# Starting the second mixer's output projection inside the recurrence's tail

**Profiler page.** How to read it: one execution, slowest core, us unless ns; L and a number is a source line. 1 busy time by engine, 2 the same in 40 slices (tenths; PEclk the granted TensorE clock), 3 DMA queues, 4 the chain that set the end, 5 groups by cost and what they waited for, 6 DMA issues and landing times.

```text
span 1998.6 us, 43869 instructions
## 1 busy us (share of the span) xinstructions
PE 1884.6 (94%) x18252; PEld 1730.5 (87%) x18252; DVE 1061.9 (53%) x1864; ACT 768.8 (38%) x1216; POOL 598.1 (30%) x327
## 2 busy tenths in 40 slices
PE   6899899999999998999998998989799999999996
PEld 3765699999999998878877887878699999999996
DVE  4497755442144547947566666666455443144423
ACT  4111335552155435237454232323144553145521
POOL 2300153444244445211111111111044444344442
PEclk8999899999999999899998999999899999999998
DMA  8666332222122221120110000000022222122221
GB/s 346 269 263 231 133 131 80 74 81 73 67 73 73 89 69 42 51 75 33 43 60 2 3 3 3 3 3 3 7 74 74 73 73 87 61 74 73 81 77 62
DMA packets 35344, 159.67 MB, mean 80 GB/s; under 512 B 3936, under 2 KB 4448, under 8 KB 28560
## 3 DMA queue, kind: packets, MB, share of 16 engines
q1 hardware_dynamic: 32832, 152.02, 20.9%
q10 hardware_dynamic: 1872, 3.61, 0.5%
q0 software_dynamic: 512, 2.13, 0.3%
HBM read 154.73 MB, written 3.01 MB: 79 GB/s over the span
## 4 chain that ended last, share of the span: by engine, by line
PE 83%; DVE 7%; ACT 3%; issue 3%; POOL 2%; DMA 2%; SPq 0%; DVEq 0%; PEldq 0%; POOLq 0%; ACTq 0%; PEld 0%
PE ps L220 18%; PE ps L222 18%; PE ps L221 18%; PE ps L1931 10%; PE ps L1970 2%; PE ps L706 2%; PE ps L696 2%; PE ps L1910 2%; PE ps L366 2%; DMA arena<-in_mod_w 2%; PE ps L1506 1%; PE ps L1227 1%; PE ps L1508 1%; PE ps L1507 1%; PE ps L2054 1%
## 5 line engine op out<-in xcount | busy, mean ns | idle before, releaser
L259 POOL TENSOR_TENSOR w_lo<-wslot,w_hi 128x1024 fp32r<-128x1024 f32 x130 | 319.7, 2460 | 690.5 <-ACT w_hi L254 690.5
L220 PE MATMUL ps<-xa_hi,w_hi 128*128 128x322 f32 (+1 forms) x1440 | 446.1, 310 | 0.0
L222 PE MATMUL ps<-xa_hi,w_lo 128*128 128x322 f32 (+1 forms) x1440 | 446.0, 310 | 0.0
L221 PE MATMUL ps<-xa_lo,w_hi 128*128 128x322 f32 (+1 forms) x1440 | 444.9, 309 | 0.0
L220 PEld LDWEIGHTS ps<-xa_hi,w_hi 128*128 128x128 f32 x1440 | 271.8, 189 | 0.2
L254 ACT ACTIVATE w_hi<-wslot 128x1024 fp32r<-128x1024 f32 x130 | 138.1, 1062 | 347.2 <-PE ps L222 289.8
L221 PEld LDWEIGHTS ps<-xa_lo,w_hi 128*128 128x128 f32 x1440 | 271.3, 188 | 0.2
L222 PEld LDWEIGHTS ps<-xa_hi,w_lo 128*128 128x128 f32 x1440 | 271.2, 188 | 0.0
L1931 PE MATMUL ps<-arena 64*64 64x64 f32 (+2 forms) x5760 | 243.3, 238 | 15.0 <-DVE arena L2238 12.6
L1931 PEld LDWEIGHTS ps<-arena 64*64 64x64 f32 x5760 | 214.5, 136 | 31.4 <-DVE arena L2238 16.7
L220 PE MATMUL ps<-hid_hi,d_hi 128*128 128x320 f32 x704 | 218.0, 310 | 3.9 <-POOL hid_lo L1106 3.9
(11 more groups left out here) (214 smaller groups left out, 3315.8 us busy)
## 6 DMA issues: line engine op xcount, KB each, us to landing
arena<-in_mod_w SPq DMA_DIRECT2D x48, 1024.0 KB, 7.1
wslot<-in_ffn_up SPq DMA_DIRECT2D x88, 512.0 KB, 3.5
wslot<-in_ffn_down SPq DMA_DIRECT2D x32, 704.0 KB, 4.0
wslot<-in_cd_w SPq DMA_DIRECT2D x22, 512.0 KB, 3.5
wslot<-in_w_out SPq DMA_DIRECT2D x16, 512.0 KB, 3.5
wslot<-in_ab_w SPq DMA_DIRECT2D x12, 512.0 KB, 8.1
x<-in_x_fm SPq DMA_DIRECT2D x2, 1280.0 KB, 7.3
out_y<-arena ACTq DMA_DIRECT2D x8, 320.0 KB, 2.4
```

Source lines behind the costliest of these rows:

```text
L220: nc.tensor.matmul(out, wh[:, m], hi[:, kk, t], start=(kk == 0), stop=False)
L221: nc.tensor.matmul(out, wh[:, m], lo[:, kk, t], start=False, stop=False)
L222: last = nc.tensor.matmul(out, wl[:, m], hi[:, kk, t], start=False, stop=(kk == k_all - 1))
L259: pool.tensor_tensor(wl[:, :], wslot[:, s, 0:tile_cols[base]], wh[:, :], ALU.subtract).then_inc(lo_ready, 1)
```

**Starting point.**

| what | value |
|---|---|
| time, median of 3 runs (lowest, highest) | 1999.63 us (1998.32, 2001.02) |
| profiled execution, its time and its span | 2000.47 us, 1998.6 us |
| TensorE matmul busy | 1884.6 us (94%) |
| VectorE busy | 1061.9 us (53%) |
| ScalarE busy | 768.8 us (38%) |
| GpSimd busy | 598.1 us (30%) |
| share of TensorE in the chain that ended last | 83% |

**Reference program.**

```python
y = y_f + y_b
yc = y - jnp.mean(y, -1, keepdims=True)
yn = yc * lax.rsqrt(jnp.mean(yc * yc, -1, keepdims=True) + GN_EPS)
yn = yn.reshape(bsz, n, C_DIM) * ln_g.astype(f32) + ln_b.astype(f32)
bonus = jnp.sum(r * (kd_f + kd_b) * r_k.astype(f32), -1, keepdims=True) * v
out = (yn + bonus.reshape(bsz, n, C_DIM)) * g.astype(f32)
...
out = jnp.concatenate([yc, yd], -1) @ w_out
...
xc = xc + mc[2] * oc
xl = xl + ml[2] * ol
```

**Patch.** The split parts of the mixer's result get other addresses, over matrices of the recurrence that are dead by then. The gate between the recurrence and the output product goes. The product takes its chunks in another order, attention first and the last pair of heads last (the rows of the weight matrix are turned to match, on the host). ScalarE splits the two first weight tiles and 7 of the 8 chunks as soon as the last unit's matrices are read; GpSimd, no longer VectorE, takes the low parts of those 7 after the first weight tile's low part, and takes that of the second weight tile only when the last chunk is final. The gate values of the last pair are computed ahead of the recurrence's last outputs and copied out by ScalarE. The last pair's affine, bonus and gate are rearranged: two operations are made before the reciprocal (bonus plus ln_b, times gate; y times ln_g, times gate), and after it only a multiplication by the reciprocal root and an addition. The last chunk is split by ScalarE and VectorE.

```diff
--- before.py
+++ after.py
@@ -319,7 +319,7 @@
         h_hi, h_lo = parts("h_hi", 5120, KD, T), parts("h_lo", 31360, KD, T)
         h1_hi, h1_lo = parts("h1_hi", 16640, KD, T), parts("h1_lo", 21760, KD, T)
         y_hi, y_lo = parts("y_hi", 0, KD, T), parts("y_lo", 10256, KD, T)
-        y1_hi, y1_lo = parts("y1_hi", 10256, KD, T), parts("y1_lo", 15376, KD, T)
+        y1_hi, y1_lo = parts("y1_hi", 15360, KD, T), parts("y1_lo", 20480, KD, T)
 
 
         MOD_TILES = 24
@@ -564,9 +564,14 @@
             before = (KD - BY_POOL) * (layer + 1) + KD * layer
             return lambda kk: pe.wait_ge(src_lo["dve"], before + kk + 1)
 
-        def source_hi(act, a, hi, ks):
-            for k in ks:
-                nc.scalar.activation(hi[:, k, :], a[:, k, :], ACT.Copy).then_inc(src_hi, 1)
+        def chunk_of_y1(pe):
+
+            def chunk(kk):
+                if kk < KD - 1:
+                    pe.wait_ge(src_lo["pool"], 2 * BY_POOL + kk + 1)
+                else:
+                    pe.wait_ge(src_lo["dve"], 2 * (KD - BY_POOL) + KD + 1)
+            return chunk
 
         def source_lo(eng, who, turn, a, hi, lo, ks):
 
@@ -1793,7 +1798,7 @@
                 at_position[entry[key][3]] = entry[key]
 
             todo = [(-1, [("decay", "act", 2), ("rate", "act", 2)])] + [(n, unit_entries(n)) for n in range(len(UNITS))]
-            todo += [(END, [("mean", "dve", 2), ("var", "act", 2), ("gate", "dve", 2)])]
+            todo += [(END, [("gate", "act", 2), ("mean", "dve", 2), ("var", "act", 2)])]
             for n, names in todo:
                 for name, who, banks in names:
                     for g in range(banks):
@@ -2076,6 +2081,8 @@
             need((LAST, "RM", 2))
             for r in range(ROUNDS):
                 chain(LAST, r)
+            for g in range(2):
+                round_of((END, "gate", g), scan_w[:, HP - 1, 2 * P:3 * P], lg)
             outputs(LAST)
             wait(y_read, len(UNITS))
             for g in range(2):
@@ -2083,8 +2090,9 @@
             wait(tail_sq, HP)
             for g in range(2):
                 round_of((END, "var", g), head_ones, rkv[:, HP - 1, :])
-            for g in range(2):
-                round_of((END, "gate", g), scan_w[:, HP - 1, 2 * P:3 * P], lg)
+
+            wait(emptied["act"], entry[END, "var", 1][2])
+            wait(emptied["dve"], entry[END, "mean", 1][2])
 
         def take_act(wait, key, out, src, f=ACT.Copy, **how):
             wait(filled, entry[key][0] + 1)
@@ -2165,8 +2173,23 @@
 
             for n in range(len(UNITS)):
                 unit(n)
+
+            wait(emptied["dve"], entry[LAST, "RM", 2][2])
+            tile_hi(act, cd["out"], 0, 0)
+            tile_hi(act, cd["out"], 0, 1)
+            for n in range(KD - 1):
+                nc.scalar.activation(y1_hi[:, n, :], ycat1[:, Y1_OF[n], :], ACT.Copy).then_inc(src_hi, 1)
+            for g in range(2):
+                take_bank((END, "gate", g), half(last_gate, g), half_bank((END, "gate", g)))
             tail_square(END, HP - 1)
             tail_root(END)
+            act.wait_ge(last_y, 1)
+            nc.scalar.activation(y1_hi[:, KD - 1, :], ycat1[:, Y1_OF[KD - 1], :], ACT.Copy).then_inc(src_hi, 1)
+
+
+        Y1_OF = (4, 5, 6, 7, 0, 1, 2, 3)
+        last_gate = rkv[:, 0, :]
+        last_y = sem("last_y")
 
         class UnitStart:
 
@@ -2383,12 +2406,21 @@
                 chain(LAST, r)
             y_add(LAST)
             tail_mean(END, HP - 1)
+
+            y, bonus = ycat1[:, HP - 1, :], rkv[:, KA + HP - 1, :]
+            wait(emptied["act"], entry[END, "gate", 1][2])
+            wait(emptied["dve"], entry[LAST, "bonus", 1][2])
+            wait(emptied["dve"], entry[END, "mean", 1][2])
+            st(nc.vector.scalar_tensor_tensor(out=bonus, in0=bonus, scalar=pcol("ln_b", HP - 1), in1=last_gate, op0=ALU.add, op1=ALU.mult))
+            st.wait()
+            st(nc.vector.scalar_tensor_tensor(out=last_gate, in0=y, scalar=pcol("ln_g", HP - 1), in1=last_gate, op0=ALU.mult, op1=ALU.mult))
             for part in range(4):
                 tail_root(END, part)
-            tail_norm(END, HP - 1)
-            tail_affine(HP - 1)
-            tail_add(HP - 1)
-            tail_gate(END, HP - 1)
+            st.wait()
+            wait(tail_sq, HP)
+            st(nc.vector.tensor_tensor(y, last_gate, rs[:, :], ALU.mult))
+            st.wait()
+            nc.vector.tensor_tensor(y, y, bonus, ALU.add).then_inc(last_y, 1)
 
         def scan_pool(pool, st):
             wait = Waits(pool)
@@ -2422,7 +2454,14 @@
                     key_matrix(n + 1)
             wait(step_read, STEPS_READ * len(UNITS))
             pool.dma_start(io["new_state"], fins).then_inc(fin_out, 16)
+            tile_lo(pool, cd["out"], 0, 0)
+            for n in range(KD - 1):
+                pool.wait_ge(src_hi, 3 * KD + n + 1)
+                pool.tensor_tensor(y1_lo[:, n, :], ycat1[:, Y1_OF[n], :], y1_hi[:, n, :], ALU.subtract).then_inc(src_lo["pool"], 1)
             pool.wait_ge(fin_out, 16)
+
+            pool.wait_ge(last_y, 1)
+            tile_lo(pool, cd["out"], 0, 1)
 
 
         def pass_gate(eng, n):
@@ -2495,10 +2534,9 @@
             cd_pe(pe)
             attn_pe(pe)
             scan_pe(pe)
+            last_product_pe(pe, cd["out"], KD, y1_hi, y1_lo, 2, chunk_of_y1(pe), with_sum=False)
+            ffn_pe(pe, 1)
             pass_gate(pe, 1)
-            last_product_pe(pe, cd["out"], KD, y1_hi, y1_lo, 2, chunk_of_ycat(pe, 1), with_sum=False)
-            ffn_pe(pe, 1)
-            pass_gate(pe, 2)
 
         @block.scalar
         def _(act):
@@ -2524,10 +2562,6 @@
             cd_act(act)
             attn_act(act)
             scan_act(act)
-            pass_gate(act, 1)
-            tile_hi(act, cd["out"], 0, 0)
-            source_hi(act, ycat1, y1_hi, range(KD))
-            tile_hi(act, cd["out"], 0, 1)
             act.wait_ge(mod_done, 12)
 
             def square_and_xa(i, s):
@@ -2537,7 +2571,7 @@
             parts_act(act, cd["out"], KD, then=ffn[1, 0, "up"], use=square_and_xa)
             root_act(act, 4, KD, 0)
             ffn_act(act, st, 1)
-            pass_gate(act, 2)
+            pass_gate(act, 1)
             root_act(act, 5, KD, 0)
             for k in range(KD):
                 act.wait_ge(y_out, k + 1)
@@ -2565,15 +2599,16 @@
             cd_dve(dve, st)
             attn_dve(dve, st)
             scan_dve(dve, st)
-            pass_gate(dve, 1)
-            source_lo(dve, "dve", 3 * KD, ycat1, y1_hi, y1_lo, range(KD))
+            dve.wait_ge(src_hi, 4 * KD)
+            nc.vector.tensor_tensor(y1_lo[:, KD - 1, :], ycat1[:, Y1_OF[KD - 1], :], y1_hi[:, KD - 1, :],
+                                    ALU.subtract).then_inc(src_lo["dve"], 1)
             with dve.Fori(0, KD // 2) as i:
                 for s in range(2):
                     residual_of(dve, cd["out"], 2 * KD, i, s)
                     xa_lo_of(dve, 2, i * 2 + s)
             rms_dve(dve, st, 4)
             ffn_dve(dve, st, 1)
-            pass_gate(dve, 2)
+            pass_gate(dve, 1)
             final_dve(dve, st, 5)
 
         @block.gpsimd
@@ -2590,13 +2625,10 @@
             ffn_parts_pool(pool, 0)
             cd_pool(pool)
             scan_pool(pool, st)
-            pass_gate(pool, 1)
-            for s in range(2):
-                tile_lo(pool, cd["out"], 0, s)
             last_parts_pool(pool, cd["out"], KD, 2, ffn[1, 0, "up"])
             ffn_pool(pool, 1)
             ffn_parts_pool(pool, 1)
-            pass_gate(pool, 2)
+            pass_gate(pool, 1)
 
 
 
@@ -2700,7 +2732,9 @@
     io["ab_v"] = np.ascontiguousarray(w[:, AD:2 * AD].reshape(KD, P, AD).transpose(1, 0, 2))
     t = tile_out(w, KD)
     io["ab_w"] = np.concatenate([t[[12 + i // 2 if i % 2 == 0 else 8 + i // 2 for i in range(8)]], t[0:4]])
-    io["w_out"] = np.concatenate([tile_out(w, KD) for w in a["w_out"]])
+
+    turned = a["w_out"][1].reshape(KD, P, D)[[4, 5, 6, 7, 0, 1, 2, 3]].reshape(D, D)
+    io["w_out"] = np.concatenate([tile_out(w, KD) for w in (a["w_out"][0], turned)])
     up = [tile_out(w, KD) for w in a["ffn_up"]]
     io["ffn_up"] = np.concatenate([np.stack([u[KF:], u[:KF]], 1).reshape(2 * KF, P, KD * P) for u in up])
     io["ffn_down"] = np.concatenate([tile_out(w, KH) for v in a["ffn_down"] for w in (v[:KH * P], v[KH * P:])])
```

**Estimate beforehand.** One dependent chain bounds the tail, then TensorE bounds the kernel. Product start 11 us earlier, less 0.5 to 1.5 us at the last chunk, puts the first tile about 10.5 us earlier: 1989.2 us, 8 in 10 between 1987.0 and 1992.4.

**After the run.** The edit hardly moved the run time (-0.25%).

The changed kernel took 1994.51 us (median of 8 runs, 1993.32 to 1996.90) against 1999.24 us for the kernel before (median of 8, 1998.31 to 2001.02): ratio 0.9975, 95% interval 0.9965 to 0.9985, or 4.7 us faster. The forecast was 1989.2 us, between 1987.0 and 1992.4. The direction was right, and less than half of the expected gain came.

A forecast was written before the change was run, and what follows sets the result against it.

The forecast's parts named there:

- The step that failed: Tail's two early VectorE operations: GpSimd's seven low parts can hold them up, for up to 1 us.
- 0.5 to 1.5 us in all: Last chunk of the output product: this much of the 11 us earlier start is lost waiting for it.
- The prediction's way to a slower kernel: Tail: GpSimd and VectorE block each other, low parts take twice their time, later throttling; 2005 us; chance of slower 0.02.
- the sum: Output product: starts 11 us earlier, 0.5 to 1.5 us lost at last chunk; first output tile ends about 10.5 us earlier.
- the seven chunks begin at half clock: Output product's start: seven chunks at half clock for some 5 us, then at full, end near 1449.5.
- The early start: Output product: starts at about 1441.2 instead of 1452.3, 11 us earlier, as seven of eight chunks start at the variance copy.
- The gate product ahead of the recurrence's last outputs: Before the tail: four matmuls, near half of 2.51 us at full clock, less 0.4 us idle filled, about +0.9 us.
- The last low part: Last chunk: its low part meets GpSimd's second weight tile, 2.46 us instead of median 0.81; chunk comes near 1450 to 1451.

**Why the prediction was right in direction and wrong in size.**

**The main cause.** Two operations on VectorE were put ahead of the reciprocal to take work off the path, and the first of them (bonus plus ln_b, times gate) became the path. It was under way for 7.86 us where 0.89 us is its own work, because GpSimd was making seven low parts in one unbroken string (10.61 us) and VectorE's operation, with two SBUF operands, ended only 0.68 us after the last of them. With the string taken away (ScalarE wrote zeros in place of the seven low parts) it took 0.89 us, the stretch from the recurrence's last step to the third update of x by the output product, behind which all traces take the same time, went from 42.8 to 34.2 us, and the kernel took 1985.78 us against 1997.04 us of the changed kernel beside it. With a further subtraction of 2.39 us at the string's end it took 10.18 us. With GpSimd made to wait for each subtraction before the next it took 2.13 us and the kernel 1990.74 us.

**The step that failed.** The prediction said that GpSimd's seven low parts could hold up the two early operations "for up to 1 us", and that 0.5 to 1.5 us in all would be lost at the last chunk. It had seen that GpSimd blocks VectorE: in the kernel before, one low part took 2.46 us instead of 0.81 while GpSimd split a weight tile. It took that for one meeting with one operation. The hold was 7.0 us (7.86 - 0.89), and 6.1 us of it were on the path, since the roots were out at 1436.28 and the reciprocals began at 1442.39. Where 0.5 to 1.5 us of TensorE's time were to be lost ahead of the last chunk, 8.75 us were. The Trainium skill, "SBUF — State Buffer", section "Who interferes with whom", says that a VectorE instruction with two SBUF inputs contends with a GpSimd instruction that reads SBUF; its section "SBUF: two separate sides" says that the one that starts first has their shared pair of ports for its whole instruction. The trace agrees on the kinds of instruction that meet. On the length the traces decide: VectorE was kept out over the four whole subtractions behind the one that it met. The reciprocals, with one input, kept 4.19 us beside the string when they were put ahead of the two early operations; the first of these, begun as the string ended, then took 0.99 us, and the kernel 1989.55 us.

The prediction's way to a slower kernel had the block through the whole tail, but on the wrong engine: it had each of GpSimd's low parts take twice its time and TensorE wait for each. GpSimd's seven took 1.52 to 1.57 us each in the middle of this, and TensorE went through them without a stop.

**A second loss that was not in the sum.** TensorE, having done its seven chunks by 1442.8, stood idle for 8.75 us, and its granted clock fell to 0.5; the last chunk of the first output tile and the first part of the second ran at 1.2 GHz. In the trace with matmuls put into that idle time the clock stayed at 1.00 and the same stretch was 2.57 us shorter. The Trainium skill, "TensorE: Matmul & The Clock Gate", section "What's actually happening", has the clock follow how busy TensorE has been; the two traces agree. The launch's time did not resolve these 2.57 us (1994.63 us with the matmuls, 1994.51 us without). This loss is a consequence of the first: with the string away the wait was 2.7 us and the clock stayed full. The prediction also had the seven chunks begin at half clock and end about 8 us after their start; they ran at full clock and ended 6.4 us after it (1442.8 - 1436.34), which gained nothing while the last chunk was late.

**The early start was right, and came out larger than forecast.** The product was expected to start 11 us earlier. Counted from the recurrence's last step it started 22.4 us behind it before (1452.27 - 1429.86) and 9.6 us after (1436.34 - 1426.77), 12.8 us earlier. Two terms differ inside that. The gate product ahead of the recurrence's last outputs was expected to run at full clock and to cost 0.9 us; it ran at half clock, and the outputs began 2.4 us behind the last step (1429.15 - 1426.77) instead of 0.3 (1430.19 - 1429.86), so it cost about 2. But from 1430 on the clock was full, and the two sums (mean and variance) took 1.34 us each instead of 2.50, so that the roots were out 9.5 us behind the last step instead of 10.4. In the kernel before, the clock was at half from 1431 to 1440. The two misses go opposite ways, so that the 11 us came as near as they did is in part luck. Why the clock rose here, whether by the gate product that filled the idle time or by where the activity fell, was not tried.

**The last low part.** VectorE's low part of the last chunk was expected to take 2.46 us instead of 0.81 because it meets GpSimd's split of the second weight tile; it took 2.35. This term was right.

**The sum.** The product started 12.8 us earlier; but the last chunk was ready 24.7 us behind the last step (1451.51 - 1426.77), 2.3 us later than the whole product had begun before. What was gained is that only the last chunk of the first tile was then still to do: its x update came 5.2 us earlier (26.97 us behind the last step against 32.20), and by the third update 1.8 of it was given back (the first part of the second tile ran at half clock). That is 3.4 us. With the string away the stretch was 12.1 us shorter than before (46.26 - 34.19), where the forecast had the first tile 10.5 us earlier; and of the 0.5 to 1.5 us that the prediction set aside for the last chunk, its sum took only the 0.5. The other 1.3 us of the measured 4.7 was not traced to a cause; it lies within what varies ahead of the tail: one and the same kernel reached the recurrence's last step at 1426.77 and at 1431.95 us, and its median was 1994.51 us in one set of runs and 1997.04 us in another, 4.7 and 1.9 us below the kernel before.

**What to carry to other kernels.**

An operation moved ahead of a wait is free only if it can end before the wait does, so look at what the other engines do at that place. Where GpSimd works through a string of SBUF subtractions, keep VectorE's operations with two SBUF operands off it, put one-operand work (here the reciprocals) there instead, or break the string with waits that are not yet met (here for GpSimd's own last subtraction): each of these two edits alone, the reciprocals first or the waits, made the changed kernel's tail 5 us shorter. The waits lengthen the string, so look at what meets its end. And count what TensorE's idle time ahead of a product costs behind it, in clock.

**What the runs showed of the hardware that was not expected.**

- GpSimd's hold on VectorE lasts over a whole string of its instructions when no wait between them is still unmet: 7.86 us in a string of seven subtractions of 1.55 us each, 10.18 us when the string was 2.39 us longer. A wait between each two, for the subtraction before, brought it to 2.13 and 2.06 us.
- A VectorE operation held in this way is shown as busy, and it ended 0.7 us after GpSimd's last: 0.68 us after the string of seven, 0.69 us after the string that was 2.39 us longer.
- Beside the same string, four reciprocals of 128x160 took 4.19 us, as they did in the kernel before without it, and y's last addition, with one operand in PSUM, took 0.82 us, also as before.
- The granted clock of the tail was 0.50 from 1431 to 1440 us in the kernel before, and 1.00 in the changed kernel from 1430 us, about the last outputs, until TensorE's idle time. In the changed kernel the gate product fills the time ahead of these outputs; that this is the cause was not tried.
- A string on VectorE did not keep GpSimd out in this way. In the kernel before, GpSimd's split of the second weight tile began in the middle of VectorE's eight low parts, which also have two SBUF operands and followed each other without a break (GpSimd alone needs 2.34 us for it):

```profile
1449.67 9.78 DVE L575 TENSOR_TENSOR y_lo<-arena,y_hi 128x640 fp32r<-128x640 f32 x8 [1.87 <-ACT y_hi L569]
1454.98 3.05 POOL L259 TENSOR_TENSOR w_lo<-wslot,w_hi 128x1024 fp32r<-128x1024 f32 x1 [3.54 <-ACT w_hi L254]
```

GpSimd's split took 3.05 us instead of 2.34, so it got in after some 0.7 us, and the low part that VectorE had next took 2.99 us instead of 0.81 (the 2992 ns in the earlier trace rows). This is one meeting; it was not tried by an experiment.
